# Triangular inverses grown for two token tiles at a time, with the level from 16 to 32 on blocks of 32 rows

## What was changed

The inverses of two tiles (8 heads and tiles, `PAIR`) are grown together, so each step of a level is issued once for a pair instead of once for a tile. For the level 16 to 32, V and X are held compactly as `V32` and `X32` (each row holds only the 32 columns of its own block), the matmuls are 32x32 with 16 columns, four to a head, U is read directly, and the masking on POOL goes away (ACT scales the copy of Y by 0 or 1 per row instead). ACT then copies the blocks into the full V and X (`place_V`, `place_X`), which POOL clears once. The later levels do the same matmuls as before, twice as many to a step. At the start, the fourth tile's mean square goes ahead of the scaling of the third, and the third tile's scaling is shared by DVE and ACT as the fourth's was. All places in `AT` are set anew; a few are shown.

```diff
--- before.py
+++ after.py
...
-    "POOL um": [2580, 3869, 4229, 4681, 5538, 6125, 6389, 7149],
+    "POOL clear": [1381],
...
+    "ACT Xd": [3935, 4624, 5784, 7380],
+    "ACT Vd": [4094, 4698, 6016, 7542],
...
-    "PE Y4": [3860, 4220, 4560, 5180, 5771, 6380, 7140, 7670],
-    "PE X4": [3890, 4250, 4620, 5270, 5810, 6430, 7260, 7700],
-    "PE Y5": [3930, 4300, 4641, 5400, 5821, 6620, 7340, 7870],
-    "PE solve": [4100, 4430, 5000, 5700, 6310, 6990, 7590, 8550],
...
+    "PE Y4": [3890, 4520, 5680, 7300],
+    "PE X4": [3910, 4620, 5710, 7360],
+    "PE Y5": [3950, 4640, 5730, 7400],
+    "PE solve": [4220, 4480, 5150, 5590, 6350, 7030, 7730, 8600],
...
-        at = sb(scope, "at", [P, HEADS, P])
+        at = gam
...
         U = sb(scope, "U", [P, U_RING, HEADS, P])
-        um = sb(scope, "um", [P, HEADS, P])
-        VX = sb(scope, "VX", [P, 2, HEADS, P])
-        V, X = VX[:, 0, :, :], VX[:, 1, :, :]
-        ab_rows = VX[0:16, :, :, :].rearrange("p a h n -> p (a h n)")
-        Y = sb(scope, "Y", [P, HEADS * CHUNK])
+        VX32 = sb(scope, "VX32", [P, 2, PAIR, SUB32])
+        V32, X32 = VX32[:, 0, :, :], VX32[:, 1, :, :]
+        g_rows = VX32[0:NT * HEADS, 0, 0:4, :].rearrange("p a n -> p (a n)")
+        V = sb(scope, "V", [P, PAIR, P])
+        X = sb(scope, "X", [P, PAIR, CHUNK])
+        ab_rows = V[0:16, :, :].rearrange("p g n -> p (g n)")
+        Y = sb(scope, "Y", [P, PAIR * CHUNK])
```

POOL:

```diff
...
-            def level_mask(t):
-                pool.wait_ge(u_ready.sem, u_ready.at(t))
-                if t > 0:
-                    pool.wait_ge(y_mm.sem, y_mm.at(t - 1, 1))
-                pool.tensor_tensor(um[:, :, :], U[:, t % U_RING, :, :], masks[:, :].unsqueeze(1).broadcast_to([P, HEADS, P]), ALU.mult)\
-                    .then_inc(um_ready.sem, 1)
+            def clear_V():
+                pool.wait_ge(ab_T.sem, 1)
+                pool.memset(V[:, :, :], 0.0).then_inc(consts_ready.sem, 1)
+                pool.memset(X[:, :, :], 0.0).then_inc(consts_ready.sem, 1)
 
             def carry(t):
...
```

ACT:

```diff
...
                 square_rows(t)
-            act.wait_ge(row_r_ready.sem, row_r_ready.at(3))
-            act.wait_ge(row_sq_part.sem, 1)
-            act.activation(x_in[:, 3, HALF:DM], x_in[:, 3, HALF:DM], ACT.Copy, scale=row_r[:, 3:4]).then_inc(x_scaled_act.sem, 1)
+            for t in range(2, 4):
+                act.wait_ge(row_r_ready.sem, row_r_ready.at(t))
+                act.wait_ge((row_sq_act if t == 2 else row_sq_part).sem, 2 if t == 2 else 1)
+                act.activation(x_in[:, t, HALF:DM], x_in[:, t, HALF:DM], ACT.Copy, scale=row_r[:, t:t + 1]).then_inc(x_scaled_act.sem, 1)
             split_hi(0)
...
+            def take_Y(p, n):
+                act.wait_ge(y_mm.sem, y_mm.at(p, n))
+                if n == 1:
+                    act.activation(Y[:, 0:PAIR * BLK], PS[:, B_Y, 0:PAIR * BLK], ACT.Copy, scale=even_odd[:, 1:2]).then_inc(y_ready.sem, 1)
+                    return
                 rows = slice(CHUNK, P) if n == 3 else slice(0, P)
-                wide = HEADS * (SUB32 if n == 2 else CHUNK)
+                wide = PAIR * (SUB32 if n == 2 else CHUNK)
                 act.activation(Y[rows, 0:wide], PS[rows, B_Y, 0:wide], ACT.Copy).then_inc(y_ready.sem, 1)
 
-            def take_corners(t):
-                act.wait_ge(v_mm.sem, v_mm.at(t, 1))
+            def solved_before(p):
+                if p == 0:
+                    act.wait_ge(consts_ready.sem, N_CONSTS + 2)
+                else:
+                    act.wait_ge(vnew_mm.sem, vnew_mm.at(2 * p - 1))
+
+            def place_V(p):
+
+                act.wait_ge(v32_ready.sem, v32_ready.at(p))
+                solved_before(p)
+                for q in range(4):
+                    r = slice(SUB32 * q, SUB32 * (q + 1))
+                    ins = act.activation(V[r, :, r], V32[r, :, :], ACT.Copy)
+                ins.then_inc(placed.sem, 1)
+
+            def place_X(p):
+
+                act.wait_ge(x_ready.sem, x_ready.at(p, 1))
+                if p == 0:
+                    act.wait_ge(consts_ready.sem, N_CONSTS + 2)
+                for q in range(2):
+                    r = slice(SUB32 * q, SUB32 * (q + 1))
+                    ins = act.activation(X[r, :, r], X32[r, :, :], ACT.Copy)
+                ins.then_inc(placed.sem, 1)
+
+            def take_corners(p):
+                act.wait_ge(v_mm.sem, v_mm.at(p, 1))
+                solved_before(p)
                 for b in range(2):
                     r, c = slice(CHUNK * b, CHUNK * b + SUB32), slice(CHUNK * b + SUB32, CHUNK * (b + 1))
-                    ins = act.activation(V[r, :, c], PS[r, B_Y, P:2 * P].rearrange("p (h n) -> p h n", h=HEADS), ACT.Copy, scale=-1.0)
+                    ins = act.activation(V[r, :, c], PS[r, B_Y, HALF // 2:HALF].rearrange("p (g n) -> p g n", g=PAIR), ACT.Copy, scale=-1.0)
                 ins.then_inc(v_ready.sem, 1)
 
-            def take_corner(t):
-                act.wait_ge(v_mm.sem, v_mm.at(t))
-                act.activation(V[0:CHUNK, :, CHUNK:P], PS[0:CHUNK, B_Y, HALF // 2:HALF].rearrange("p (h n) -> p h n", h=HEADS),
-                               ACT.Copy, scale=-1.0).then_inc(v_ready.sem, 1)
+            def take_corner(p):
+                act.wait_ge(v_mm.sem, v_mm.at(p))
+                act.activation(V[0:CHUNK, :, CHUNK:P], PS[0:CHUNK, B_Y, :].rearrange("p (g n) -> p g n", g=PAIR), ACT.Copy, scale=-1.0)\
+                    .then_inc(v_ready.sem, 1)
 
...
```

PE:

```diff
...
+                pe.wait_ge(v_ready.sem, v_ready.at(t // 2))
                 pe.wait_ge(v_in_ready.sem, v_in_ready.at(t))
                 if t > 0:
                     pe.wait_ge(r_ready.sem, r_ready.at(t - 1))
                 rhs = r_in if t > 0 else v_in
-                each_head(lambda h: pe.matmul(bank4(B_S)[:, h, :], V[:, h, :], rhs[:, h, :], start=True, stop=True), vnew_mm)
+                each_head(lambda h: pe.matmul(bank4(B_S)[:, h, :], V[:, t % 2 * HEADS + h, :], rhs[:, h, :], start=True, stop=True), vnew_mm)
 
             def update(t):
...
 
-            def level_Y(t):
-                pe.wait_ge(um_ready.sem, um_ready.at(t))
-                pe.wait_ge(x0_ready.sem, x0_ready.at(t))
-                if t > 0:
-                    pe.wait_ge(v_ready.sem, v_ready.at(t - 1, 1))
-                    pe.wait_ge(y_ready.sem, y_ready.at(t - 1))
+            def tile_head(p, g):
+                return (2 * p + g // HEADS) % U_RING, g % HEADS
+
...
+            def level_Y(p):
+                pe.wait_ge(x0_ready.sem, x0_ready.at(p))
+                if p > 0:
+                    pe.wait_ge(v_ready.sem, v_ready.at(p - 1))
+                    pe.wait_ge(y_ready.sem, y_ready.at(p - 1))
                 else:
                     pe.wait_ge(cum_ready.sem, 1)
-                each_head(lambda h: pe.matmul(PS[:, B_Y, h * CHUNK:(h + 1) * CHUNK], um[:, h, :], halves(X[:, h:h + 1, :], 4, 0),
-                                              start=True, stop=True), y_mm)
-
-            def level_X(t):
-                pe.wait_ge(y_ready.sem, y_ready.at(t, 1))
-                each_head(lambda h: pe.matmul(PS[:, B_Y, HALF // 2 + h * CHUNK:HALF // 2 + (h + 1) * CHUNK], V[:, h, :], Y[:, h * CHUNK:(h + 1) * CHUNK],
-                                              start=True, stop=True), x_mm)
-
-            def corners_Y(t):
-                pe.wait_ge(x_ready.sem, x_ready.at(t, 1))
-                for h in range(HEADS):
+                for g in range(PAIR):
+                    slot, h = tile_head(p, g)
+                    for q in range(4):
+                        r = slice(SUB32 * q, SUB32 * (q + 1))
+                        mm = pe.matmul(PS[r, B_Y, g * BLK:(g + 1) * BLK], U[r, slot, h, r], X32[r, g, 0:BLK], start=True, stop=True)
+                mm.then_inc(y_mm.sem, 1)
+
+            def level_X(p):
+                pe.wait_ge(y_ready.sem, y_ready.at(p, 1))
+                for g in range(PAIR):
+                    for q in range(4):
+                        r, cols = slice(SUB32 * q, SUB32 * (q + 1)), slice(g * BLK, (g + 1) * BLK)
+                        mm = pe.matmul(PS[r, B_Y, HALF // 2 + g * BLK:HALF // 2 + (g + 1) * BLK], V32[r, g, :], Y[r, cols], start=True, stop=True)
+                mm.then_inc(x_mm.sem, 1)
+
+            def corners_Y(p):
+                pe.wait_ge(x_ready.sem, x_ready.at(p, 1))
+                for g in range(PAIR):
+                    slot, h = tile_head(p, g)
                     for b in range(2):
                         r, c = slice(CHUNK * b, CHUNK * b + SUB32), slice(CHUNK * b + SUB32, CHUNK * (b + 1))
-                        mm = pe.matmul(PS[c, B_Y, h * SUB32:(h + 1) * SUB32], U[r, t % U_RING, h, c], X[r, h, r], start=True, stop=True)
+                        mm = pe.matmul(PS[c, B_Y, g * SUB32:(g + 1) * SUB32], U[r, slot, h, c], X32[r, g, :], start=True, stop=True)
                 mm.then_inc(y_mm.sem, 1)
 
-            def corners_V(t):
```

(199 more changed lines are left out.)

132 lines of the change are left out of this document (31 added, 101 removed), and 50 rows, old and new, of the table AT.

## What the kernel has to compute

```python
def rms_norm(x, w):
    y = x * lax.rsqrt(jnp.mean(x * x, axis=-1, keepdims=True) + EPS)
    return y * w
...
def gated_delta_rule(q, k, v, g, beta):            # CHUNK = 64, 4 heads of 128
    ...
    a_strict = jnp.where(tri_strict, jnp.einsum('bhnid,bhnjd->bhnij', k_beta, k) * gamma, 0.0)
    rhs = jnp.concatenate([v_beta, k_beta * jnp.exp(g)[..., None]], axis=-1)
    sol = lax.linalg.triangular_solve(a_strict + eye, rhs, left_side=True, lower=True)
    u, w = sol[..., :dv], sol[..., dv:]
    ...
    def step(state, inp):
        u_c, w_c, qd_c, kt_c, a_c, gl_c = inp
        v_new = u_c - jnp.einsum('bhcd,bhde->bhce', w_c, state)
        o_c = jnp.einsum('bhcd,bhde->bhce', qd_c, state) + jnp.einsum('bhij,bhje->bhie', a_c, v_new)
        state = state * gl_c[..., None, None] + jnp.einsum('bhcd,bhce->bhde', kt_c, v_new)
        return state, o_c
...
h = rms_norm(x, norm_w)                            # 1024 x 1024
qa, ka, va, za, qb, kb, vb, zb, ab, bb, gate = jnp.split(h @ w_in, split_points, axis=-1)
ya = diff_attention(qa, ka, va, ...) * jax.nn.silu(za)
yb = rms_norm(gated_deltanet(qb, kb, vb, ab, bb, ...), gdn_norm_w) * jax.nn.silu(zb)
merged = gates[0] * (ya @ w_up_da) + gates[1] * (yb @ w_up_gdn)
x = x + merged @ w_out
```

## Where the time went without the edit

| what | value |
|---|---|
| time, median of 3 runs | 406.93 us (406.82 to 408.72) |
| the profiled execution's own time | 400.43 us |
| its span on the slowest core | 398.7 us |
| PE busy, share of the span | 378.1 us, 95% (2312 instructions) |
| DVE busy | 287.9 us, 72% |
| ACT busy | 231.5 us, 58% |
| POOL busy | 106.6 us, 27% |
| share of PE in the chain that ended last | 82% |
| the matmuls of level 16 to 32 (L1597, L1602), 8 a tile each | first 128.2, last 278.3 us |
| start to start of neighbouring 512-column products in the stream | 0.23 us |
| start of the first 64x64 burst (L1630) to the next product | 0.61 us, 8 passes |
| Y copies on ACT (L1026) | 24, 8.4 us busy in all |
| masking of U on POOL (L783) | 8, 1.32 us each |

### Its profile

The page is one execution under the profiler, slowest core; times in us unless marked ns, Lnnn a source line. Parts: engine busy times, 40 slices in busy tenths (PEclk is TensorE's granted clock), DMA queues, the critical chain, the costliest instruction groups (busy, mean ns, idle before and its releaser), DMA issues.

```text
span 398.7 us, 6673 instructions; the slowest of 8 cores (391.2 to 398.7 us)
## 1 busy us (share of the span) xinstructions
PE 378.1 (95%) x2312; PEld 298.4 (75%) x2312; DVE 287.9 (72%) x702; ACT 231.5 (58%) x540; POOL 106.6 (27%) x99
## 2 busy tenths in 40 slices
PE   0899999979979999999999999999999999999986
PEld 0688578668878786888888787887878847688655
DVE  2694796668988889799896597366643359996395
ACT  2755843566545568576666526433653567987460
POOL 3562000031000120500331420433001375564543
PEclk9999998989999999999999999999999999999999
DMA  7973040813365233224252223212398277757861
GB/s 210 318 179 90 8 104 24 186 53 97 87 131 161 60 76 79 58 76 107 57 132 69 60 60 80 82 26 58 89 239 303 45 246 263 210 188 237 257 217 53
DMA packets 27305, 50.58 MB, mean 127 GB/s; under 512 B 3760, under 2 KB 4232, under 8 KB 27272
## 3 DMA queue, kind: packets, MB, share of 16 engines
q1 hardware_dynamic: 26056, 48.04, 42.4%
q10 hardware_dynamic: 1216, 2.12, 2.2%
HBM read 49.61 MB, written 0.54 MB: 126 GB/s over the span
## 4 chain that ended last, share of the span: by engine, by line
PE 82%; DMA 8%; ACT 4%; DVE 3%; issue 2%; POOL 1%; SPq 0%; ACTq 0%; DVEq 0%
PE PS L1324 8%; PE PS L1326 8%; PE PS L1328 8%; PE PS L1308 6%; PE PS L1306 6%; PE PS L1304 5%; PE PS L1383 5%; DMA w_raw<-in_w_in 3%; PE PS L1373 3%; DMA kv<-in_x 2%; PE PS L1650 2%; PE PS L1575 2%; PE PS L1348 2%; PE PS L1389 2%; PE PS L1597 2%; DMA grow<-g_dram 2%
## 5 line engine op out<-in xcount | busy, mean ns | idle before, releaser
L760 POOL TENSOR_TENSOR w_late_lo<-w_late,w_late_hi 128x512 fp32r<-128x512 f32 x28 | 38.8, 1399 | 55.9 <-ACT w_late_hi L860 55.9
L852 ACT ACTIVATE w_hi<-w_raw 128x512 fp32r<-128x512 f32 x62 | 38.4, 631 | 25.8 <-PE PS L1328 19.5
L1935 DVE TENSOR_TENSOR w_lo<-w_raw,w_hi 128x512 fp32r<-128x512 f32 x56 | 38.2, 685 | 15.2 <-ACT w_hi L852 15.1
L1324 PE MATMUL PS<-w_hi,h_hi 128*128 128x512 f32 x112 | 45.9, 410 | 0.0
L1328 PE MATMUL PS<-w_hi,h_lo 128*128 128x512 f32 x112 | 45.4, 405 | 0.0
L1326 PE MATMUL PS<-w_lo,h_hi 128*128 128x512 f32 x112 | 44.7, 399 | 0.0
L1800 DVE SCALAR_TENSOR_TENSOR kv<-pre,half_conv,kv 128x512 f32<-128x512 f32 x48 | 35.4, 745 | 3.3 <-ACT kv L952 2.9
L860 ACT ACTIVATE w_late_hi<-w_late 128x512 fp32r<-128x512 f32 x56 | 32.2, 625 | 7.1 <-DMA w_late<-in_w_in 3.5
L1941 DVE TENSOR_TENSOR w_late_lo<-w_late,w_late_hi 128x512 fp32r<-128x512 f32 x28 | 27.3, 992 | 8.5 <-ACT w_late_hi L860 8.5
L1308 PE MATMUL PS<-h_hi,w_lo 128*128 128x512 f32 x76 | 32.1, 423 | 0.0
L1304 PE MATMUL PS<-h_hi,w_hi 128*128 128x512 f32 x76 | 31.4, 413 | 0.5 <-ACT pre L943 0.5
(11 more groups left out here) (320 smaller groups left out, 946.8 us busy)
## 6 DMA issues: line engine op xcount, KB each, us to landing
w_raw<-in_w_in SPq DMA_DIRECT2D x92, 256.0 KB, 3.3
w_late<-in_w_in SPq DMA_DIRECT2D x18, 512.0 KB, 5.3
kv<-in_x SPq DMA_DIRECT2D x8, 512.0 KB, 8.6
w_late<-in_w_out SPq DMA_DIRECT2D x8, 512.0 KB, 4.6
grow<-g_dram ACTq DMA_DIRECT2D x8, 256.0 KB, 3.3
w_late<-in_w_up_gdn SPq DMA_DIRECT2D x4, 512.0 KB, 5.8
w_late<-in_w_up_da SPq DMA_DIRECT2D x4, 512.0 KB, 5.4
key_mask<-in_mask SPq DMA_DIRECT2D x1, 512.0 KB, 6.2
```

Source lines behind the costliest of these rows:

```text
L760: pool.tensor_tensor(late_lo(s), place, late_hi(m).bitcast(F32), ALU.subtract).then_inc(late_lo_ready.sem, 1)
L852: act.activation(hi, place, ACT.Copy).then_inc(w_hi_ready.sem, 1)
L1324: pe.matmul(bank, h_hi[:, k, toks], hi, start=k == 0, stop=False)
L1935: dve.tensor_tensor(lo, slab_place(s)[0], hi.bitcast(F32), ALU.subtract).then_inc(w_lo_ready.sem, 1)
```

## Expected

The prediction took PE to bound the kernel where the change acts: 406.9 less 7.6 for the small matmuls, less 0.8 at the start, plus 1.5 for copies and waits, gives 400.0 us, range 396.5 to 404.8.

## Timing with the edit

Faster: a run takes 2.6% less time than it did.

| what | before | after |
|---|---|---|
| time, median of 6 runs | 406.88 us (400.43 to 408.72) | 392.3 us (387.96 to 395.35) |
| ratio of the times | | 0.9735, 95% interval 0.9692 to 0.9778 |
| the profiled execution's own time | 400.43 us | 392.29 us |
| spans of the cores, fastest and slowest | 391.2 and 398.7 us | 380.1 and 390.5 us |

The kernel became 2.65% faster. The ratio leaves out runs in the chip's second, slower state, four of the six of before (406.82 to 408.72 us) and one of the six of after (395.35 us). Before it stands on 400.43 and 400.62 us, so the change is worth about 400.5 x 0.0265 = 10.6 us, by the interval 8.9 to 12.3; the five runs after are 391.2 us in the mean, which is 9.3 less than 400.5. The 14.6 us between the two medians are not all the change's own.

What follows compares the result with a forecast made beforehand.

Steps and rivals of the forecast that it cites:

- the price of a narrow pass: Level 16 to 32 on PE: a 16-column 32x32 pass costs 17 ns, 1.4 us a step, saving 0.8 us a pair.
- the base: Whole kernel: the time before, 406.9 us, from which the forecast savings were subtracted.
- saving of 6.9 us: Whole kernel: 7.6 us off for the inverses' small matmuls, 0.8 off at the start, 1.5 added.
- The price of a switch: Stream to small matmuls on PE: 0.3 us fixed each; four other steps switching once a pair save 1.1 us.
- The start: Kernel start: fourth tile's mean square moved ahead, so the scaling PE waits for comes about 0.8 us earlier.
- The waits: Inverses: ACT's added copies and fewer, shorter gaps between longer steps may make PE wait; 1.5 us added.
- The strongest way to the other side: 512 narrow passes issue at some 35 ns, adding 9 us; with waits at shorter gaps 409 us; slower given 0.07.

## Looking back

### Why the prediction was wrong

The forecast was 400.0 us with a range from 396.5 to 404.8; 392.3 was measured, 7.7 us less. The direction and the place were right. Two steps failed: the price of a narrow pass, which made the saving too small by 4.2 us, and the base of 406.9 us that the saving was taken from, which was 6.4 too high. Had the same saving of 6.9 us been taken from 400.5 us, the forecast would have been 393.6. The measured parts below give a saving 4.0 us larger than forecast; with the 6.4 that is 10.4, and 2.7 us go the other way, which is less than the spread of the runs after (387.96 to 395.35 us) and is left open.

**The main cause.** The kernel is faster because TensorE, which before waited only 0.2 us where the inverses are grown, spends 12.5 us less on the small matmuls of the triangular inverses: between the same two passes of the stream (119.6 to 302.5 us before, 119.4 to 291.7 after, on a core at full clock) it is busy 170.2 us for 182.7. That stretch shrank by 10.6 us; the ratio of 0.9735 to 400.5 us gives as much for the whole kernel (8.9 to 12.3 by its interval). Two parts bring this. One is the narrow matmuls: with the level 16 to 32 put back to full-shape matmuls in the changed kernel (on operands that leave the inverses wrong), TensorE was busy 7.5 us more and the ratio rose to 0.989. The other is the pairing: with each step issued in two halves, so that the stream is interrupted as often as before, it was busy 7.3 us more and the ratio was 0.991. With both it was busy 183.3 us (182.7 before), which is 13.1 more than in the changed kernel and not 7.5 + 7.3, and the ratio was 1.014, though GpSimd and VectorE kept their lighter load. So what was taken from these two engines did not make the kernel faster; whether the 3.0 us that TensorE waits in that last kernel hide a small gain from it isn't shown.

**The step that failed: the price of a narrow pass.** The forecast took 17 ns for a 32x32 pass from the level 32 to 64 of the kernel before and gave the 64 narrow passes of a step 1.4 us. They cost 0.87 us: their passes start 8.7 ns apart. Eight such steps make 4.2 us, the largest error in the saving. The 17 ns were true of what they were read from, which had two blocks of the array in rotation; the new level has four. The reading that would have given this is that one block starts a pass every 32 ns, and it stood in the trace of before, core 5, where the level 32 to 64 ends with passes on a single block:

```profile
126.66 0.32 PE L1624 MATMUL PS<-Y,VX 32*32 32x32 f32 x5
```

The last of the five is about 0.19 us long, so four steps from start to start take 0.13 us, 32 ns each. On two blocks the mean is 16.6 ns, on four 8.7. With 32 columns instead of 16 in the changed kernel's first such step it stayed at 8.8 ns, and with 16 columns but one block at a time in the second it went to 27 ns in the mean, 31 or 32 within a block, so the rotation and not the column count sets it. The Trainium skill's page "TensorE: Matmul & The Clock Gate", section "Wait — 56ns, not 53.3ns?", says that start to start never falls below about 25 ns however few the columns. On one block the trace agrees, with no start less than 31 ns behind the last; over four blocks the measurement decides against it, with 8.7 ns in the mean. The Trainium skill says on the same page, in its part "Packing small matmuls — row/col tiling", that matmuls on different 32x32 tiles run concurrently. The trace agrees.

**The price of a switch was right.** The forecast put 0.3 us on every switch of the stream to small matmuls and back, and 1.1 us a pair on having the four later steps once. The bursts of the two traces give 1.17 us a pair (a 64x64 step, for one, costs 1.26 us for a pair where it cost two times 0.81). The Trainium skill's page "TensorEngine Tiling (Array Packing)", section "Key Properties", says that a change of tiling mode drains the engine. The trace shows a price that fits: a 32x32 burst costs 0.87 us for 64 passes in 0.55, some 0.3 us over them, and a full-shape burst 0.9 us for 8 passes of 104 ns, less than 0.1 over them. That it is a drain no run here shows.

**The start was oversized.** The forecast gave 0.8 us to the earlier mean square, since the scaling behind it comes that much earlier. From the last square of the start to the first product it is 5.15 us in the median over 48 cores with the new start and 5.42 over 16 with the old, and 5.23 in both when the kernels before and after alone are compared: 0.3 us or nothing, inside a spread that is larger (the middle halves of the cores are 0.7 to 0.9 us wide). On core 5 the last scaling started at 12.04 us instead of 12.43 while TensorE's transposes ran 3.7 us without a gap in both kernels, and the first product started at 15.5 us in both.

**The waits were sized about right by luck.** The forecast left 1.5 us for shorter gaps between the steps of the inverses. Those gaps cost 0.2 us on core 5. A wait of 1.9 us came from 289 us on instead, which no step of the forecast has: ScalarE's order now has roundings of late weights ahead of a rounding that TensorE needs, and stands 7.3 us there until the first of them lands. With these four behind the early ones TensorE's idle time in the stretch fell from 2.2 us to 0.2 (medians of the cores), and the half-clock stretches that followed it on four of eight cores went too.

**The other step that failed: the base.** The forecast took its saving from 406.9 us, the median of three runs, though the execution from whose trace all its prices were read had taken 400.43 us. The ratio stands on 400.5, so 6.4 us of the way from 406.9 to the time of after are not the change's work. With the measured terms, and 0.3 us for the start, which isn't shown to be real, the sum is 400.5 - 12.5 - 0.3 + 1.9 = 389.6 us, where the ratio gives 389.9 (388.2 to 391.6) and the five runs themselves 391.2 in the mean.

The strongest way to the other side, narrow passes of 35 ns, would have come nearly true with one block at a time (31 or 32 ns within a block).

### What to carry to other kernels

Price a small matmul by the blocks of the array that its neighbours use, and not by its shape alone: find passes in the trace on one block and on two before taking a time over to four. Count how often a stream of full-size products is interrupted, since each interruption by small tiles costs as much as some thirty passes on four blocks; gather small steps of independent problems into one. When the places of all steps are set anew, look on every in-order engine for work that waits for a load ahead of work that the bounding engine needs: here the one new long wait, 1.9 us, came from that. And take the base of a forecast from the same executions as its prices.

### What the runs showed of the hardware

A 32x32 block of the array starts an fp32 pass every 31 or 32 ns, with 16 columns as with 32, and up to four diagonal blocks in rotation work side by side, at 8.7 ns a pass. Interrupting the stream with 32x32 or 64x64 matmuls costs TensorE about 0.3 us over the passes, with full-shape ones less than 0.1. Near the end of the inverses TensorE was idle for 1.8 to 2.8 us on four cores, and its granted clock fell there to 1.2 GHz, half its level, for 3.4 us; on the other four it was idle for 0.8 to 1.9 us and the clock stayed. Such a stretch of 3.4 us costs about 1.6 us. With the idle time taken away no core showed one there.
